# Attention outputs formed with features on the partitions instead of tokens

**Trace summary.** One profiled execution on the slowest core, in us unless ns is written; L12 is line 12 of the kernel. 1 busy time (PEld: TensorE's weight loads), 2 busy tenths in 40 slices (PEclk: granted clock), 3 DMA queues, 4 the chain that ended last, 5 costly groups with the idle time before them and its releaser, 6 DMA issues.

```text
span 1985.5 us, 22961 instructions
## 1 busy us (share of the span) xinstructions
PE 1882.6 (95%) x8672; PEld 1551.3 (78%) x8672; DVE 1084.0 (55%) x1321; ACT 720.8 (36%) x801; POOL 205.7 (10%) x125
## 2 busy tenths in 40 slices
PE   6998999999999999699999999899999999999986
PEld 5777877888888788477888888688887788888865
DVE  7557655444444788755444433566755544444455
ACT  4225634334333311344443432432234434433342
POOL 1410000000000476200000000022600000000000
PEclk9978999999999999799999999798999999999998
DMA  5310033333233321023333233232202333333321
GB/s 139 100 56 15 11 96 85 106 93 97 79 99 98 85 61 46 21 85 85 85 106 100 70 102 88 64 92 62 78 30 85 106 91 99 91 88 88 99 77 55
DMA packets 285993, 159.46 MB, mean 80 GB/s; under 512 B 16138, under 2 KB 284493, under 8 KB 285933
## 3 DMA queue, kind: packets, MB, share of 16 engines
q1 hardware_dynamic: 285055, 156.90, 27.7%
q0 software_dynamic: 624, 1.67, 0.3%
q10 hardware_dynamic: 254, 0.07, 0.0%
HBM read 156.51 MB, written 2.10 MB: 80 GB/s over the span
## 4 chain that ended last, share of the span: by engine, by line
PE 88%; DVE 8%; ACT 2%; issue 1%; DMA 0%; POOL 0%; SPq 0%; DVEq 0%; ACTq 0%
PE ps L753 27%; PE ps L755 26%; PE ps L754 26%; PE ps L937 2%; DVE wlo L1216 1%; PE ps L922 1%; DVE sqacc L1236 1%; PE ps L899 1%; PE ps L1093 1%; DVE rstd L1258 1%; DVE ps L1599 1%; ACT whi L482 0%; DVE act_lo L1246 0%; PE ps L1120 0%; DMA xt<-in_x_dram 0%
## 5 line engine op out<-in xcount | busy, mean ns | idle before, releaser
L753 PE MATMUL ps<-act_hi,whi 128*128 128x512 f32 x1764 | 707.4, 401 | 40.3 <-DVE act_lo L1248 21.8
L754 PE MATMUL ps<-act_lo,whi 128*128 128x512 f32 x1764 | 698.3, 396 | 0.0
L755 PE MATMUL ps<-act_hi,wlo 128*128 128x512 f32 x1764 | 696.9, 395 | 0.0
L1216 DVE TENSOR_TENSOR wlo<-raw,whi 128x2048 fp32r<-128x2048 f32 x158 | 367.4, 2325 | 245.8 <-ACT whi L482 244.8
L753 PEld LDWEIGHTS ps<-act_hi,whi 128*128 128x128 f32 x1764 | 337.7, 191 | 130.0 <-issue 31.6
L482 ACT ACTIVATE whi<-raw 128x2048 fp32r<-128x2048 f32 x166 | 316.7, 1908 | 223.5 <-PE ps L755 217.0
L755 PEld LDWEIGHTS ps<-act_hi,wlo 128*128 128x128 f32 x1764 | 338.2, 192 | 72.5
L754 PEld LDWEIGHTS ps<-act_lo,whi 128*128 128x128 f32 x1764 | 338.4, 192 | 69.4 <-issue 1.2
L1230 DVE TENSOR_TENSOR t<-ps,rstd 128x512 f32<-128x512 f32 (+1 forms) x151 | 103.6, 688 | 226.6 <-PE ps L755 226.6
L753 PE MATMUL ps<-hid_hi,whi 128*128 128x512 f32 x528 | 208.0, 394 | 0.0
L755 PE MATMUL ps<-hid_hi,wlo 128*128 128x512 f32 x528 | 207.0, 392 | 0.0
(11 more groups left out here) (306 smaller groups left out, 1607.6 us busy)
## 6 DMA issues: line engine op xcount, KB each, us to landing
raw<-in_ffn_w_gate_dram SPq DMA_DIRECT2D x44, 512.0 KB, 3.9
raw<-in_ffn_w_up_dram SPq DMA_DIRECT2D x44, 512.0 KB, 5.1
raw<-in_w_gate_upffn_dram SPq DMA_DIRECT2D x44, 512.0 KB, 4.4
raw<-in_ffn_w_down_dram SPq DMA_DIRECT2D x32, 384.0 KB, 3.1
raw<-in_conv_w_pw_dram SPq DMA_DIRECT2D x24, 512.0 KB, 4.3
raw<-in_w_in_dram SPq DMA_DIRECT2D x24, 512.0 KB, 4.4
raw<-in_ffn_w_down_dram SPq DMA_DIRECT2D x32, 320.0 KB, 3.6
raw<-in_w_down_dram SPq DMA_DIRECT2D x16, 384.0 KB, 3.4
```

What stands on the lines that cost most here:

```text
L753: pe.matmul(out, lhs[0], rhs[0], start=start, stop=False)
L754: pe.matmul(out, lhs[0], rhs[1], start=False, stop=False)
L755: return pe.matmul(out, lhs[1], rhs[0], start=False, stop=stop)
L1216: ve.tensor_tensor(wlo[:, n % 2], raw[:, n % 2], whi[:, n % 2].bitcast(F32), ALU.subtract)\
```

**Old kernel.**

| | before |
|---|---|
| median of 3 runs | 1985.81 us (1982.19 to 1987.09) |
| profiled execution: time, span | 1987.27 us, 1985.5 us |
| mean granted clock of TensorE | 0.961 |
| PE matmul busy | 1882.6 us (95%) |
| PE weight load busy | 1551.3 us (78%), overlaps PE |
| DVE (VectorE) busy | 1084.0 us (55%) |
| ACT (ScalarE) busy | 720.8 us (36%) |
| POOL (GpSimd) busy | 205.7 us (10%) |
| chain that ended last | PE 88%, DVE 8%, ACT 2% |

**Computes.**

```python
o_cmp, p_cmp = compressed_branch(q, kcmp, vcmp, slopes)      # 31 compressed tokens
idx = selection_indices(p_cmp, s)                            # 8 of 8 blocks: all of them
o_sel = selected_branch(q, kv_heads(ks), kv_heads(vs), idx, slopes)
o_win = window_branch(q, kv_heads(kw), kv_heads(vw), slopes)
g = jax.nn.sigmoid(gate...)                                  # one gate per token, head and branch
o = g[..., 0:1] * o_cmp + g[..., 1:2] * o_sel + g[..., 2:3] * o_win
o = o.transpose(0, 3, 1, 2, 4).reshape(b, s, NSA_WIDTH)
y_pool = multiscale_pool(u, w_pool, pool_scale)
return jnp.concatenate([o, y_pool], axis=-1) @ w_out
```

**Patch.** V is kept with zeros in the columns of the other group (`v_pad`, zeroed by GpSimd), so that both groups of a pair sum into one bank with 128 features on the partitions and 512 tokens as columns; V is the stationary operand and the transposed probabilities move. The compressed branch does the same with `vbd`. The factor of a token must now stand along the columns: GpSimd multiplies gate and reciprocal, repeated 64 times, into `rg`; TensorE multiplies that with the identity (`repeat_factors`); ScalarE copies it to `factor`. `acc` then needs no closing transposes. The rows of `mix_w_out` are laid out on the host in the order of the pairs, and many semaphores are merged under new names.

```diff
-             ("v_tm", [P, 2, TB, P], F32), ("cmp_hi", [P, 16, 62], F32R), ("cmp_lo", [P, 16, 62], F32R),
...
-             ("kbd_lo", [P, 2 * NCP], F32R), ("vbd", [P, GR, HPG * DH], F32),
+             ("kbd_lo", [P, 2 * NCP], F32R), ("vbd", [P, GR, HPG, P], F32),
...
-        otmp = t2[:, 0].rearrange("p (g b d) -> p g b d", g=GR, b=TB)
+             ("rg", [P, TB, P], F32), ("cmx", [P, 32], F32), ("csm", [P, 32], F32),
+         ], [("cmp_hi", [P, 16, 62], F32R), ("cmp_lo", [P, 16, 62], F32R)], [("v_pad", [P, 2, TB, GR, P], F32)])
+
+        otmp, factor = t2[:, 0], t2[:, 1]
 
         def flat(v):
...
+            pool.wait_ge(panel_done, N0["cv"] + 1)
+            pool.memset(v_pad[:, :, :, :, :], 0.0).then_inc(sem("att_zero"), 1)
             biases_of(0)
...
-            for r in range(1, HPG):
-                biases_of(r)
+            def spread_factors(p):
+
+                pool.wait_ge(sem("rec_set"), p + 1)
+                if p:
+                    pool.wait_ge(sem("r_ready"), p)
+                r, b = p // 2, p % 2
+                gates = g_tm[:, :, :].rearrange("p b (g c) -> p g b c", g=GR)[:, :, :, 3 * r + 1 + b]
+                pool.tensor_tensor(rg[:, :, :].rearrange("p b (g d) -> p g b d", g=GR),
+                                   rec[:, :, :].unsqueeze(3).broadcast_to([P, GR, TB, DH]),
+                                   gates.unsqueeze(3).broadcast_to([P, GR, TB, DH]), ALU.mult).then_inc(sem("rg_set"), 1)
+
+            biases_of(1)
+            for p in range(2 * HPG):
+                spread_factors(p)
+                if p % 2 and p < 4:
+                    biases_of(2 + p // 2)
 
...
             for p in range(2 * HPG):
                 copy_pt(p, 0)
+                act.wait_ge(sem("r_ready"), p + 1)
+                act.activation(factor, ps[7][:, :], ACT.Copy).then_inc(sem("r_copied"), 1)
                 if p < 2 * HPG - 1:
                     exps(p + 1, 0)
...
             for k in range(4):
-                act.wait_ge(sem("oT_ready"), k + 1)
-                cast(act_hi[:, k], ps[4 + k][:, :], "o_hi")
+                act.wait_ge(sem("o_added"), 2 * k + 2)
+                cast(act_hi[:, k], acc[:, k], "o_hi")
...
-            for b in range(TB):
+            for r in range(HPG):
                 for g in range(GR):
-                    ins = pe.matmul(ps[b][:, g * 256:(g + 1) * 256], pc_t[:, g, b * P:(b + 1) * P], vbd[:, g],
-                                    start=True, stop=True)
-                ins.then_inc(sem("c_pv"), 1)
+                    ins = pe.matmul(ps[r][:, :], vbd[:, g, r], pc_t[:, g], start=g == 0, stop=g == GR - 1)
+                ins.then_inc(sem("cmp_pe"), 1)
 
...
             def scores(p, blocks, sig):
                 u, b = 2 * p + g, p % 2
                 pe.wait_ge(sem("pt_v"), u + 1)
                 pe.wait_ge(sem("pt_a"), 2 * u + 2)
-                if p and g == 0:
+                if g == 0:
+                    pe.wait_ge(sem("r_copied"), p + 1)
+                start_of = {0: 0, 1: 512, 3: 896, 2: 1024}
+                for kb in range(TB):
+                    w = S - kb * P
+                    ins = pe.matmul(ps[7][:, kb * P:], v_pad[:, b, kb, g], pts[g][:, start_of[kb]:start_of[kb] + w],
+                                    start=g == 0 and kb == 0, stop=g == GR - 1 and kb == TB - 1,
+                                    skip_group_check=True)
+                ins.then_inc(sem("pv_ready"), 1)
+
+            def repeat_factors(p):
+
+                pe.wait_ge(sem("rg_set"), p + 1)
+                if p:
                     pe.wait_ge(sem("pv_out"), p)
-                start_of = {0: 0, 1: 512, 3: 896, 2: 1024}
-                for qb in range(TB):
-                    for kb in range(qb + 1):
-                        o, c = start_of[kb] + (qb - kb) * P, g * 256 + qb * DH
-                        ins = pe.matmul(ps[7][:, c:c + DH], pts[g][:, o:o + P], v_tm[:, b, kb, g * DH:(g + 1) * DH],
-                                        start=kb == 0, stop=kb == qb)
-                ins.then_inc(sem("pv_ready"), 1)
+                for b in range(TB):
+                    ins = pe.matmul(ps[7][:, b * P:(b + 1) * P], rg[:, b], ident[:, :], start=True, stop=True)
+                ins.then_inc(sem("r_ready"), 1)
 
...
                 transposed(p, 0)
                 if p + 2 < pairs:
                     first_scores(p + 2)
+                repeat_factors(p)
                 transposed(p, 1)
                 weighted(p, 0)
                 if p + 2 < pairs:
                     second_scores(p + 2)
                 weighted(p, 1)
-
-
-            pe.wait_ge(sem("o_added"), pairs)
-            for k in range(4):
-                for b in range(TB):
-                    ins = pe.transpose(ps[4 + k][:, b * P:(b + 1) * P], acc[:, b, k * P:(k + 1) * P], ident[:, :])
-                ins.then_inc(sem("oT_ready"), 1)
 
             panel2("mix", 0, ks=[4, 5, 6, 7, 0, 1, 2, 3],
...
-                seq.link(ve.tensor_copy(v_tm[:, br, :, :].rearrange("p k c -> p (k c)"), ps[6 + br][:, :]))
+                ve.wait_ge(sem("att_zero"), 4)
+                for g in range(GR):
+                    h = slice(g * DH, (g + 1) * DH)
+                    ins = ve.tensor_copy(v_pad[:, br, :, g, h],
+                                         ps[6 + br][:, :].rearrange("p (k c) -> p k c", k=TB)[:, :, h])
+                seq.link(ins)
             for b in (0, 2):
...
             def factors(p):
 
                 ve.wait_ge(sem("p_ready"), 2 * p + 2)
-                r, b = p // 2, p % 2
-                seq.link(ve.reciprocal(rec[:, :, :], sm[:, p % 2]))
-                gates = g_tm[:, :, :].rearrange("p b (g c) -> p g b c", g=GR)[:, :, :, 3 * r + 1 + b]
-                seq.link(ve.tensor_tensor(rg[:, :, :], rec[:, :, :], gates, ALU.mult))
+                if p:
+                    ve.wait_ge(sem("rg_set"), p)
+                ve.reciprocal(rec[:, :, :], sm[:, p % 2]).then_inc(sem("rec_set"), 1)
 
             def scale_out(p):
 
                 ve.wait_ge(sem("pv_ready"), 2 * p + 2)
                 if p:
                     ve.wait_ge(sem("o_added"), p)
-                ve.tensor_tensor(otmp, ps[7][:, :].rearrange("p (g b d) -> p g b d", g=GR, b=TB),
-                                 rg[:, :, :].unsqueeze(3).broadcast_to([P, GR, TB, DH]), ALU.mult)\
-                    .then_inc(sem("pv_out"), 1)
+                ve.wait_ge(sem("r_copied"), p + 1)
+                ve.tensor_tensor(otmp, ps[7][:, :], factor, ALU.mult).then_inc(sem("pv_out"), 1)
 
             def add_out(p):
 
                 ve.wait_ge(sem("pv_out"), p + 1)
                 if p:
                     ve.wait_ge(sem("o_added"), p)
-                r = p // 2
-                o = acc[:, :, :].rearrange("p b (g r d) -> p g b r d", g=GR, r=HPG)[:, :, :, r, :]
-                ve.tensor_tensor(o, o, otmp, ALU.add).then_inc(sem("o_added"), 1)
+                ve.tensor_tensor(acc[:, p // 2], acc[:, p // 2], otmp, ALU.add).then_inc(sem("o_added"), 1)
 
             def pooled(gi):
...
             for p in range(pairs):
                 if p:
                     scale_out(p - 1)
+                factors(p)
                 copy_pt(p, 0)
...
                 if p:
                     add_out(p - 1)
-                factors(p)
                 if p + 2 < pairs:
...
             lo(N0["pool"] + 1)
             for k in range(4):
-                low(act_lo[:, k], ps[4 + k][:, :], act_hi[:, k], "o_hi", k + 1, "o_lo")
+                low(act_lo[:, k], acc[:, k], act_hi[:, k], "o_hi", k + 1, "o_lo")
...
+def laid_out(name, a):
+
+    if name == "mix_w_out":
+        a = a.copy()
+        n = a.shape[-1]
+        a[0, 0:NH * DH] = a[0, 0:NH * DH].reshape(GR, HPG, DH, n).transpose(1, 0, 2, 3).reshape(NH * DH, n)
+    return a
+
```

More of the change, by code:

```diff
@@ L140, in program, with region @@
         tok_rstd = wtap[:, 1, 0:TB]
-        def region(parts):
+        def region(parts, *shared):
             got = []
@@ L147, in region @@
                     got.append(r.enter_context(nc.sbuf_tensor(name, shape, dt)))
+                for inner in shared:
+                    with ExitStack() as q:
+                        for name, shape, dt in inner:
+                            got.append(q.enter_context(nc.sbuf_tensor(name, shape, dt)))
             return got
         xt, prow = region([("xt", [P, TB, D], F32), ("prow", [P, 4, P], F32)])
-        (q_hi, q_lo, k_hi, k_lo, vf, v_tm, cmp_hi, cmp_lo, g_tm, kbd, kbd_hi, kbd_lo, vbd, ghid, w2c, cvalid, pinv, up,
+        (q_hi, q_lo, k_hi, k_lo, vf, g_tm, kbd, kbd_hi, kbd_lo, vbd, ghid, w2c, cvalid, pinv, up,
          wsum, dist, slopes, biast, s_sb, pt, acc, mx, nmx, sm, rec, rg, cmx, csm,
-         ) = region([
+         cmp_hi, cmp_lo, v_pad) = region([
              ("q_hi", [P, HPG, S], F32R), ("q_lo", [P, HPG, S], F32R), ("k_hi", [P, 2, S], F32R),
              ("k_lo", [P, 2, S], F32R), ("vf", [P, 2, S], F32),
```

(85 more changed lines are left out.)

**Predicted.** TensorE was taken to set the pace from the compressed branch's end to the output projection; 3.7 + 7.5 + 1.6 - 0.3 gave 12.5 us more, so 1998 us, range 1990 to 2007, slower at 0.73.

**Effect.** The kernel now needs 0.95% more time.

The changed kernel takes 2003.44 us (median of 5 runs, 2000.38 to 2007.34) against 1985.81 us in the same series: 17.6 us more, a ratio of 1.0095 with an interval of 1.0072 to 1.0118. The profiled execution has a span of 2001.7 us, TensorE is busy for 1891.5 us (before 1882.6), GpSimd for 211.7 us (205.7).

The account below looks back on a forecast made before the run.

Parts of the forecast that it names:

- Weighted units: Products of V with probabilities: 8 instructions, 2560 columns, 2.3 us against 2.18 us; fewer weight loads, twice the columns, no gain.
- Repeated factors: New TensorE work in the attention pairs: 8 instructions of 128 columns, 0.93 us per pair, 7.5 us in eight pairs.
- The compressed product: Compressed branch: 16 instructions of 512 columns instead of 256, 7.5 us against 3.73, so 3.7 us more on the path.
- GpSimd's later pooling sums: GpSimd's pooling starts later but should end before its result is wanted; no cost in the sum.
- Closing transposes: Before the projection: removing 16 transposes of 2.82 us returns about 0.3 us, not 4.3, since VectorE's weight split ends at 244.9.
- Handshake stalls: GpSimd multiplication and ScalarE copy per pair, mostly hidden: 0.2 us of stall per pair, 1.6 us in all, between none and 5.

**Why the prediction was right in direction and too small in size.**

The forecast was 1998 us, 12.5 us more; measured were 2003.44 us, 17.6 us more. The main cause of the slower time is additional TensorE columns in plain f32 products: with nothing but those columns added to the kernel before, it took 1997.93 us, 11.6 us more than the kernel before beside it (ratio 1.0057, 1.0038 to 1.0076, so 7.5 to 15.1 us). Two smaller causes show in the stages: half clock (TensorE granted 1.2 in place of 2.4 GHz), and at the end of the eight attention pairs a handshake, the way of a token's factor from VectorE over GpSimd, TensorE and ScalarE. The stages below come from one profile of each kernel, and fifteen runs of the kernel before spread from 1979.33 to 1991.82 us, so single terms of 1 to 2 us are less certain than the columns.

- Weighted units (the products of V with the probabilities), no gain from fewer weight loads. Held: 20 instructions of 64 columns took 2.18 us and 8 instructions with 2560 columns took 2.16 us. The new form pays 0.84 ns per column, and half of what the columns meet is zeros. The old one took 109 ns per instruction of 64 columns, more than its columns explain; that its weight loads set this is argued, no run isolates it.
- Repeated factors, 0.93 us per pair, 7.5 us in all. Nearly held per pair: 1.09 us, and the period of a pair rose from 9.15 to 10.03 us. Cutting the repeats to a quarter with all waits in place brought the period to 9.39 us, which rules out the handshake as what sets it. In the stretch of the eight pairs the columns added 5.5 us and not 7.5; the first of the eight repeats fell into the stretch ahead, which became shorter.
- The compressed product, 3.7 us more. This step failed in its size. The columns cost 3.4 us, as the changed kernel showed with the pooling sums put back to their old place (7.15 us against 3.73). But the product took 9.47 us, since TensorE had run out of work before it and the granted clock was 0.75 in the mean. The Trainium skill, on its page "TensorE: Matmul & The Clock Gate", section Part 1, says that the throttled clock is the default and activity releases it; the trace agrees, with 6.30 us of TensorE work in the 10.4 us ahead of the product, and 10.00 of 11.10 us, granted at 1.00, in the kernel with the sums put back.
- GpSimd's later pooling sums, forecast to end before their result is wanted and so put at nothing. They did end in time, at 142.3 us, but the price of nothing failed: on the way they, and the bias multiplications behind them, slowed VectorE's softmax (the mask multiplication from 1.43 to 4.22 us), and this made TensorE wait.
- Closing transposes, only 0.3 us back (the forecast's own figures, 245.44 less 244.9, leave 0.5). Held for their start: the projection began 4.2 us after the last weighted unit instead of 4.4, behind VectorE's split of the projection's weights, and with the transposes left in place and columns added it was 4.2 us too. What the forecast left out is that TensorE now idles there, and the half clock at the projection's start is longer: 0.9 us more than before the change. With 32 transposes that nobody reads put into that gap the clock stayed at 1.00 and this stretch took 1.6 us less.
- A second half-clock stretch, 1.5 us, in no term of the forecast. It lies behind TensorE's next wait, which is 2.9 us long with the change and without it. Its cause is open: the stretch is missing in the kernel before and in the one with the gap filled, and it is there with only columns added, where the projection began at the full clock.
- Handshake stalls, 1.6 us spread over all pairs. The size was near, the place wrong: none in the pairs 0 to 5, and 2.8 us in the last two, where no scores of later pairs cover the multiplication on GpSimd (17.8 us, against 15.0 us with the columns alone).
- Unforeseen on the other side: the way from the compressed product to the first weighted unit became 2.4 us shorter although a repeat of 1.09 us was put into it. The half-clock stretch there was shorter (granted 0.65 from 162 to 176 us before, 0.85 from 168 to 179.5 us after).

Up to VectorE's reciprocal ahead of the first feed-forward part the two profiles differ by 14.1 us. Columns are 8.9 us of it (3.4 in the compressed product, 4.5 in the pairs 0 to 5, 1.0 in the last two), half clock 2.3 us in the compressed product, 0.9 at the projection's start and 1.5 behind the next wait, the handshake 2.8 us, and the shorter way to the first weighted unit takes 2.4 us off; the moved sums and the closing transposes add 0.1 us. Of the remaining 3.5 us of the 17.6 no cause is shown: that part of the code is the same in both, and its time differed by 6 us among the profiles. So the direction and the main cause were forecast; that the size came as near is in part luck, since 4.7 us of half clock were left out, and so were the 2.4 us given back.

**What to carry to other kernels.**

In plain f32, count the columns that move, not the instructions: a product with short moving operands can take longer than its columns explain, and still a form with fewer weight loads gains nothing when zero padding doubles its columns. A transpose or a repeat at the end of a stage is only worth removing if it ends last there; look for what else the next stage waits for. When work of GpSimd is moved, look which VectorE instructions it will now run beside, and which TensorE work follows a gap.

**What the runs showed of the hardware.**

GpSimd's work slowed some VectorE instructions to nearly three times their duration and left others alone. Beside the pooling sums and the bias multiplications behind them, four multiplications of two SBUF operands took 4.22 instead of 1.43 us, and beside the sums four SBUF copies took 4.25 instead of 1.72 us, while a reduction with one SBUF operand kept 1.22 us and an addition with one operand in PSUM kept 1.29 us for two. With the sums put back to their old place the multiplications took 1.43 us again and the copies 4.25. The Trainium skill, on its page "VectorE: DVE Perf Modes", section "Two Vector instructions with no wait between them", says that the second read interface, which serves a second SBUF operand or a single one in a two-port mode, is shared with GpSimd. The trace agrees for the two-operand rows, which stretched, and for the reduction and the addition from PSUM, which did not; in which mode the copies ran no row shows. It was not always VectorE that paid: before the change a weight split with two SBUF operands kept 2.27 us beside the sums, and the GpSimd multiplication of 16 columns that ran with it took 2.21 us, against 0.24 us after the change.

Additional TensorE columns may pay part of their price back. In the kernel with nothing but columns added the compressed product took 3.5 us more at the full clock; then the granted clock stayed at 1.00 from 168 to 178 us, where the kernel before had 0.65 from 162 to 176 us, and the way to the first weighted unit was 3.4 us shorter (18.6 against 22.0 us). This is one profile of each kernel.
